# Moving the split weights and the split activations to the end of SBUF in a two-layer diffusion trunk

**Profiler page.** One profiled execution on the slowest core, in us unless ns is written; L12 is line 12 of the kernel. 1 busy time (PEld: TensorE's weight loads), 2 busy tenths in 40 slices (PEclk: granted clock), 3 DMA queues, 4 the chain that ended last, 5 costly groups with the idle time before them and its releaser, 6 DMA issues.

```text
span 1351.5 us, 16115 instructions
## 1 busy us (share of the span) xinstructions
PE 1299.9 (96%) x6217; PEld 1017.8 (75%) x6217; DVE 1019.1 (75%) x978; ACT 826.2 (61%) x962; POOL 89.7 (7%) x94
## 2 busy tenths in 40 slices
PE   5899999999999989999999999999999999999986
PEld 2576556788886778888888888888888888888865
DVE  0584786544446764689888888888888888888896
ACT  2444364444445374577777777777777777777763
POOL 1102100000001000000000000000000000000282
PEclk9999998999999999899999999999999999999999
DMA  9979979766655654399999999999999999999992
GB/s 350 342 268 299 343 239 298 270 218 218 218 187 201 203 179 152 130 336 367 366 380 350 356 378 373 372 375 338 365 374 370 377 368 342 377 372 371 386 359 84
DMA packets 291190, 413.90 MB, mean 306 GB/s; under 512 B 15533, under 2 KB 223688, under 8 KB 291044
## 3 DMA queue, kind: packets, MB, share of 16 engines
q1 hardware_dynamic: 282048, 391.23, 83.4%
q0 software_dynamic: 5520, 17.36, 4.0%
q10 hardware_dynamic: 3540, 4.21, 0.9%
HBM read 404.09 MB, written 5.55 MB: 303 GB/s over the span
## 4 chain that ended last, share of the span: by engine, by line
PE 84%; DVE 7%; DMA 5%; ACT 2%; issue 1%; SPq 1%; POOL 0%; DVEq 0%; ACTq 0%
PE bank L2030 81%; DMA raw<-in_w_ada 3%; DVE w_lo L570 3%; PE bank L2386 2%; PE bank L2086 1%; ACT arena L1257 1%; DMA raw<-in_ev_w_in 1%; SPq L693 1%; ACT w_hi L563 1%; DMA Gb<-gate_rows 0%; DVE sml L1800 0%; PE bank L2556 0%; DMA gate_rows<-stage 0%; DVE arena L1380 0%; DVE x L1727 0%
## 5 line engine op out<-in xcount | busy, mean ns | idle before, releaser
L570 DVE TENSOR_TENSOR w_lo<-raw,w_hi 128x2048 fp32r<-128x2048 f32 (+1 forms) x238 | 549.4, 2310 | 156.6 <-ACT w_hi L563 150.4
L563 ACT CAST w_hi<-raw 128x2048 fp32r<-128x2048 f32 (+1 forms) x238 | 451.9, 1899 | 120.6 <-PE bank L2030 80.5
L2030 PE MATMUL bank<-w_hi,x_hi 128*128 128x512 f32 x1072 | 430.8, 402 | 4.6 <-DVE w_lo L570 2.6
L2030 PE MATMUL bank<-w_hi,x_lo 128*128 128x512 f32 x1072 | 420.4, 392 | 0.0
L2030 PE MATMUL bank<-w_lo,x_hi 128*128 128x512 f32 x1072 | 419.4, 391 | 0.0
L2030 PEld LDWEIGHTS bank<-w_hi,x_hi 128*128 128x128 f32 x1072 | 201.5, 188 | 50.8 <-issue 5.9
L2030 PEld LDWEIGHTS bank<-w_hi,x_lo 128*128 128x128 f32 x1072 | 201.3, 188 | 45.4
L2030 PEld LDWEIGHTS bank<-w_lo,x_hi 128*128 128x128 f32 x1072 | 201.9, 188 | 40.5 <-issue 0.2
L570 DVE TENSOR_TENSOR w_lo<-arena,w_hi 128x2048 fp32r<-128x2048 f32 x88 | 203.0, 2307 | 36.8 <-ACT w_hi L563 36.4
L563 ACT CAST w_hi<-arena 128x2048 fp32r<-128x2048 f32 x88 | 168.0, 1909 | 31.4 <-PE bank L2030 31.4
L2030 PE MATMUL bank<-w_hi,g_hi 128*128 128x512 f32 x440 | 175.5, 399 | 6.3 <-DVE g_lo L1682 6.3
(11 more groups left out here) (314 smaller groups left out, 921.0 us busy)
## 6 DMA issues: line engine op xcount, KB each, us to landing
raw<-in_moe_w SPq DMA_DIRECT2D x352, 512.0 KB, 5.8
arena<-in_moe_w SPq DMA_DIRECT2D x176, 512.0 KB, 5.7
raw<-in_w_ada SPq DMA_DIRECT2D x88, 512.0 KB, 7.0
raw<-in_ff_w SPq DMA_DIRECT2D x66, 512.0 KB, 4.4
raw<-in_ev_w_in SPq DMA_DIRECT2D x28, 512.0 KB, 7.6
raw<-in_at_w_qkv SPq DMA_DIRECT2D x12, 512.0 KB, 5.4
raw<-in_ev_w_out SPq DMA_DIRECT2D x8, 512.0 KB, 4.6
Gb<-gate_rows POOLq DMA_DIRECT2D x8, 512.0 KB, 5.1
```

What stands on the lines that cost most here:

```text
L563: nc.scalar.copy(w_hi[:, t % SPL, c], place[:, c]).then_inc(hi_ok, 1)
L570: nc.vector.tensor_tensor(w_lo[:, t % SPL, c], raw_slot(n)[0][:, c], w_hi[:, t % SPL, c].bitcast(F32), ALU.subtract).then_inc(lo_ok, 1)
L2030: return pe.matmul(out, lhsT, rhs, start=start, stop=stop)
```

**Timings so far.**

| tensor | before | 512-byte units | rest |
|---|---|---|---|
| `x_hi`, `x_lo` | 64960, 73152 | 126, 142 | 448, 448 |
| `w_hi`, three slots of 8192 | 81344 | 158 | 448 |
| `w_lo`, three slots of 8192 | 105920 | 206 | 448 |
| `ident_r` | 151936 | 296 | 384 |
| `x_lo2` | 203776 | 398 | 0 |
| `g_hi`, `g_lo` | 209920, 211968 | 410, 414 | 0, 0 |
| `x_hi2` | 222208 | 434 | 0 |

**Reference program.**

```python
def swiglu(x, w1, w3, w2):
    return (jax.nn.silu(x @ w1) * (x @ w3)) @ w2

def moe_swiglu(x, w_router, b_router, w1, w3, w2):
    ...
    for e in range(N_EXPERTS):
        out = out + gates[:, e:e + 1] * swiglu(xt, w1[e], w3[e], w2[e]).astype(jnp.float32)
    return out.astype(x.dtype).reshape(B, L, D)
```

**Modification.** No instruction changes. `w_hi` and `w_lo` become three tensors each, one for a slot, and they and `x_hi`, `x_lo` are declared last instead of near the front. 65536 bytes leave the front, so everything declared between moves down by 65536 bytes, and the moved tensors fill the end. Worked out by the same rule of layout:

| tensor | after | 512-byte units | rest |
|---|---|---|---|
| `ident_r` | 86400 | 168 | 384 |
| `x_lo2` | 138240 | 270 | 0 |
| `g_hi`, `g_lo` | 144384, 146432 | 282, 286 | 0, 0 |
| `x_hi2` | 156672 | 306 | 0 |
| `w_hi0`, `w_lo0` | 160768, 168960 | 314, 330 | 0, 0 |
| `w_hi1`, `w_lo1` | 177152, 185344 | 346, 362 | 0, 0 |
| `w_hi2`, `w_lo2` | 193536, 201728 | 378, 394 | 0, 0 |
| `x_hi`, `x_lo` | 209920, 218112 | 410, 426 | 0, 0 |

```diff
-        x_hi = sb("x_hi", [P, KD, G * T], F32R)
-        x_lo = sb("x_lo", [P, KD, G * T], F32R)
-        w_hi = sb("w_hi", [P, SPL, 2048], F32R)
-        w_lo = sb("w_lo", [P, SPL, 2048], F32R)
...
         x_hi2 = sb("x_hi2", [P, KD, T], F32R)
+        w_hi, w_lo = {}, {}
+        for i in (0, 1, 2):
+            w_hi[i], w_lo[i] = (sb(f"w_{half}{i}", [P, 2048], F32R) for half in ("hi", "lo"))
+        x_hi = sb("x_hi", [P, KD, G * T], F32R)
+        x_lo = sb("x_lo", [P, KD, G * T], F32R)
...
-            nc.scalar.copy(w_hi[:, t % SPL, c], place[:, c]).then_inc(hi_ok, 1)
+            nc.scalar.copy(w_hi[t % SPL][:, c], place[:, c]).then_inc(hi_ok, 1)
...
-                hi, lo = (t[:, w, :].rearrange("p (k n) -> p k n", k=HALFK) for t in (w_hi, w_lo))
+                hi, lo = (t[w][:, :].rearrange("p (k n) -> p k n", k=HALFK) for t in (w_hi, w_lo))
```

More of the change, by code:

```diff
@@ L533, in split_tile @@
         def split_tile(n, k):
-            return [t[:, sp_of(n) % SPL, :].rearrange("p (k n) -> p k n", k=k) for t in (w_hi, w_lo)]
+            return [t[sp_of(n) % SPL][:, :].rearrange("p (k n) -> p k n", k=k) for t in (w_hi, w_lo)]
         def raw_slot(n):
@@ L569, in low_of @@
             c = slice(0, tile_columns(n))
-            nc.vector.tensor_tensor(w_lo[:, t % SPL, c], raw_slot(n)[0][:, c], w_hi[:, t % SPL, c].bitcast(F32),
+            nc.vector.tensor_tensor(w_lo[t % SPL][:, c], raw_slot(n)[0][:, c], w_hi[t % SPL][:, c].bitcast(F32),
                                     ALU.subtract).then_inc(lo_ok, 1)
@@ L2112, in proj @@
                 else:
-                    w_h, w_l = (t_[:, sp_of(n) % SPL, 0:KD * width].rearrange("p (k n) -> p k n", k=KD) for t_ in (w_hi, w_lo))
+                    w_h, w_l = (t_[sp_of(n) % SPL][:, 0:KD * width].rearrange("p (k n) -> p k n", k=KD) for t_ in (w_hi, w_lo))
                     for k in range(KD):
@@ L2392, in down @@
                 w = (sp_of(f[2]) + n) % SPL
-                hi, lo = (t[:, w, :].rearrange("p (j n) -> p j n", j=2) for t in (w_hi, w_lo))
+                hi, lo = (t[w][:, :].rearrange("p (j n) -> p j n", j=2) for t in (w_hi, w_lo))
                 eng.wait_ge(lo_ok, n_split(f, n))
```

**Forecast.** TensorE bounds FFN0 and the experts: matmul count times pace, set by operand placement. Common chunks -7.3, experts 3 and 7 -4.4, FFN0 -2.1 sum to -13.8, taken as -13: median 1350.94 to 1338 us, range 1332.5 to 1351.5.

**Outcome.** New time over old: 0.9897, so faster.

| | before | after |
|---|---|---|
| median, the two kernels side by side (4 runs each) | 1351.08 us (1350.05 to 1355.13) | 1338.74 us (1337.12 to 1339.17) |
| ratio, 95% interval | | 0.9897 [0.9876, 0.9918] |
| the profiled execution, and its span | 1353.26, 1351.5 | 1338.81, 1337.0 |

The kernel became quicker by 0.9% by the medians and 1.0% by the ratio: 1338.7 us where 1338 was forecast.

A forecast was written before the change was run, and what follows sets the result against it.

The forecast's parts named there:

- rival 3: Expert weight loads: DMA queues can't sustain more than 372 GB/s, so FFN0 alone gains: 1349 us; chance 0.03.
- A's run-in: Slow first six matmuls of A after W, 1.39 us to become 1.36: -0.03 a chunk in experts and FFN0.
- The common chunk: Each of 66 chunks of six experts: W -0.08 and A -0.03, together -0.11 us each, -7.3 us.
- chunks of experts 3 and 7: 22 chunks on `x_hi2`/`x_lo2`: W -0.08, A and its turn -0.08, B -0.04; 8.63 to 8.43 us, -4.4 us.
- B's run-in: Slow start of B behind two transposes, B taking 2.85 us in common chunks; left as it is in the forecast.
- The far end: The sum's larger bound, -18 us, if B's run-in, 0.04 us over 88 chunks, goes too.
- equal rest: Reading of split-product operand places: pairs with the same rest over a multiple of 512 bytes are quick.
- nearness: Reading of split-product operand places: pairs close together are quick; none over 72,000 bytes apart after the change.
- same side: Reading of split-product operand places: pairs on one side are quick; after the change all lie above byte 131072.
- 1, place isn't the cause: Slow pairs share more than an address: `g_hi`/`g_lo` are written while matmuls run; then 1351 us; chance 0.07.
- 2, blocks of 64 KB: Operand pairs are quick within one 64 KB block; gains and losses over experts, FFN0, mixer, projections net -0.4: 1350.5 us; chance 0.08.
- 4, the quick pairs lose their pace: Weights with `x_hi` go to 233.3 ns: chunks +5.3, FFN0 +2.6, in all +11: 1362 us; chance 0.12.

The follow-up runs named there:

- 64 byte gap: The after kernel with a gap of 64 bytes ahead of `w_hi0`, putting weights and `x_hi`, `x_lo` at rest 64: 1343.58 us, ratio 0.9925.
- two gaps: The before kernel with 64 bytes ahead of `x_hi` and 448 bytes behind `w_lo`, no tensor moved past another: 1340.21 us, ratio 0.9903.
- the kernel in which no pair matches (224, 160, 96): The after kernel with gaps putting weight slots 0, 1, 2 at rests 224, 160, 96, all else at rest 0: 1361.06 us, one run.

**Why the prediction was right, step by step.**

**The bound.** Right: PE's pace set both stages, up to the adds of expert 7; nothing new became late in them. VectorE's cover of 0.87 us for the next A tile was enough; rival 3 (the loads) falls with 375 GB/s and PE busy for 60 of 60 us.

**The terms.** W 2.80 to 2.72, FFN0's W 5.60 to 5.44 and the end of A's run-in came as reckoned. The common chunk is 8.41 to 8.44 (8.43 forecast), and chunks of experts 3 and 7 are the same (8.63 to 8.43 forecast), up to the adds.

**The sum.** FFN0 and the experts together lost 11.4 us where 13.8 was reckoned (13 taken). Three terms were too large. Expert 7's last five chunks were reckoned at the pace of the others, -1.0, and gave nothing, since VectorE is the bound there; the part on what would be late next looked at 640 to 700 us and not at the end. The earlier trace rows had the warning, VectorE at 35.11 of 40 us in 1245 to 1285 with GpSimd at 9.24, and so had the earlier trace rows: the prediction left VectorE's split at its median "whatever else ran", and the same row has 3370 ns as its longest. Expert 3, the odd experts on `x_hi` (1 and 5) and expert 0 gave -1.85, -1.0 each and -1.0 where -2.2 and -1.2 each were reckoned; chunks with gathers lost 0.06 to 0.18. FFN0's chunk lost 0.15 for 0.19: W and A gave 0.19, and B took 0.03 to 0.04 back. That B's run-in moves by hundredths was said, and which way wasn't known. The far end given for it, -18, is -17.3 by its own terms (13.8 and 88 x 0.04).

The profiled execution fell by 14.45 all the same, as the start and the attention stage took 3.0 us less. That isn't the change: among the kernels above whose experts run as in after, the first W of FFN0 starts between 257.5 and 265.2 us, and from the last W of FFN0 to the first W of the experts it takes 151.6 to 154.5 (before 154.35, after 152.25). The medians, 12.3 us apart, are the better measure, and the sum without those 3.0 is 0.9 short of them; no run places that 0.9, so that a forecast within 1 us of the median is in part luck.

**The reason.** The prediction left three readings open, equal rest, nearness and same side. It is the rest, taken modulo 256 and not 512; difference 64 costs about a third of what -64 does (229.1 and 233.5 ns over 226.7). The forecast didn't depend on which, since the change satisfies all three, but its words for it, equal or not, were too coarse, and the expectation for the 64 byte gap failed by that.

**The rivals.** 1, place isn't the cause: no, two gaps make the gain. 2, blocks of 64 KB: no, W is quick in the experts and in FFN0, so in slots 0 and 2, and A in 1 and 0. 4, the quick pairs lose their pace: no, weights and `x_hi` at equal rest 0 or 448 give 226.7 alike. Its price was near the mark: in the kernel in which no pair matches (224, 160, 96) FFN0 and the experts take 8.8 us more than in before, where the rival's terms for them, 5.3 and 2.6, make 7.9. The places are not those that it had in mind.

**The rule.** The Trainium skill, "TensorE: Matmul & The Clock Gate", Part 2, first step, has the weight load and the moving operand read through independent ports, so that loading takes nothing from the running matmul. The runs here don't agree as far as time goes: the same instructions take 226.7 to 234.8 ns by the difference of their two places. Whether it is at the ports that they meet, no run shows; that the longer interval is the unmatched product's own, and not that of the matmul under which its weights are loaded, speaks, by the recorded starts, against the simple form of the explanation that the prediction took. Why a difference of places costs time stays open.

**What to carry to other kernels.**

Where PE is busy throughout and no wait explains its time, read the distance between starts of equal matmuls, by operand; two paces of one shape point to the operands' places. Here it is enough to declare every stationary and every moving tensor so that their starts are equal modulo 256 bytes per partition, and a small tensor ahead of them, of a width that is no multiple of 256 bytes, spoils that where it moves the one and not the other. And a gain per chunk may be counted only for chunks in which the gaining engine is the bound: look at the last ones by themselves.

**What the runs showed that was not expected.**

- The pace depends on the operands' difference modulo 256 bytes, with a sign: 226.7 ns at 0, 229.1 at 64, 232.5 to 234.8 at the six other multiples of 32 (five of them from one execution each).
- One unmatched product of three slows the matched ones behind it: 228 ns for 226.7 in A, 232.7 for 229.9 in B, and W after it starts with a run-in.
- After the two transposes, B's first matmuls are slow even with all operands matched (2.83 to 2.85 us for 2.72); which of the two values comes isn't settled.
- VectorE's subtraction took 3.37 us for 2.29 while GpSimd worked beside it.
- PE's granted clock fell to 0.89 over 15 us (1270 to 1285 in after) around the pause in chunk 4, and eight matmuls behind it started 427 ns apart; in before it stayed at 1.00 (1283 to 1298). The pause alone doesn't tell the two apart: it was 3.18 us in after, 2.95 in before, and in the kernel with the gap of 64 it was 3.48 with the clock at 1.00.
- From the adds on, five chunks took 48.7 to 49.2 us in eleven kernels, whatever the pace of their matmuls and their clock; VectorE was busy for 47.7 to 48.6 of them.
